# Query projection and sample cache attention placed between the key and first value products of a streaming encoder step

## The chip, the cores and the metric

The kernel runs on the 8 cores of one Trainium2 chip, four to a die (cores 0 to 3 and 4 to 7). Every core runs the same program on its own 128 prompt tokens and 8 sample tokens and exchanges nothing with the others. The metric is the device time in microseconds (us) of the slowest core. Engines are named as in the profile: PE (TensorE), PEld (its weight loads), DVE (VectorE), ACT (ScalarE), POOL (GpSimd), SP (SyncE, which here only issues DMAs).

## The reference, cut to what matters

One layer of an encoder, for a prompt of 1024 tokens and a sample of 64 tokens that has a cache of 2048 earlier keys and values. The width is 1024. Both kinds of attention read one projection, and the prompt attends to the prompt, the sample to cache and sample:

```python
n = _rms_norm(x, norm_attn_g[l])
qd, kd, vd, qs, ks_, vs = _project(n, w_in[l])           # 6 times 512 columns
# differential attention: 4 heads, two softmax maps of 64 dims each, ALiBi bias
s = jnp.einsum('bqhmd,bkhmd->bhmqk', qf, kf) * (DIFF_QK_DIM ** -0.5)
p = jax.nn.softmax(s + bias, axis=-1)
a = p[:, :, 0] - lam * p[:, :, 1]
# stick-breaking attention: 8 heads of 64 dims, strictly causal
log_keep = jnp.where(causal, jax.nn.log_sigmoid(-z), 0.0)
after = lax.cumsum(log_keep, axis=3, reverse=True) - log_keep
a = jnp.where(causal, jnp.exp(jax.nn.log_sigmoid(z) + after), 0.0)
h = x + mixed @ w_out
y = _rms_norm(h + _swiglu(h, norm_ffn_g[l], w_gate[l], w_up[l], w_down[l]), norm_final_g)
```

## The kernel before, in words

All order is written out by hand: each engine has one fixed stream of instructions, and semaphores hold them together. `keys_and_values` comes first, then `attend_and_feed`.

**Keys and values.** Every core makes all keys and values of the prompt and the sample itself (1088 tokens). Inputs and weights are split into a high and a low part, and each product is three passes (`w_hi` by `xg_hi`, `w_hi` by `xg_lo`, `w_lo` by `xg_hi`). The keys are 8 tiles (u = 0 to 7) of 8 steps k, each step 9 products of 360 or 364 columns (`keys`, L418 to L421), written to three of six PSUM banks by turns and taken out by DVE (`keys_out`). The values are 18 tiles (two halves of nine, the ninth being the 64 sample tokens), 8 steps of three 512-column products each (L493 to L495), in bank n % 6, taken out by ACT (`values_out`, L260). The 16 weight units of 512 KB come through the four slots of `ring_a`; ACT makes the high part of each (`high_w`), DVE the low (`low_w`, L309), and SP reloads a slot when its low part is made. The inverse root mean squares are spread over the partitions by PE after key tiles 3 and 4 (`spread_rstd`).

**Attention.** PE then projects the queries (8 units of `w_q`, L1406), and starts the scores of the first two heads in between. `HEADS` are 4 differential heads, the sample (`AT_SAMPLE`), and 8 stick-breaking heads. The loop over heads i runs on PE, DVE and ACT. On PE step i turns the weights of head i (`turn`, L1353) with the products with the values two groups behind (`values`, L1366, L1372, L1382), then makes the scores of the heads in `scored_at[i]` (L1333). A differential head's scores are read by DVE with the bias added (`biased_scores`, L1049, twice, one for each map), exponentiated by ACT (`exps`, L863) and combined by DVE (`second_stage`, L1089). A stick-breaking head's scores go through ACT (`keep`, L872) and then a scan and a subtraction on DVE (L1093, L1096); two such heads share one scoring. The sample's scores against the cache (`far_strip`, L1300) are made in parts of 1024 keys, 16 units of `k_cache` and later 16 of `v_cache` streaming through six slots and four pieces of `kT`. The results of the eight-token sample are joined by `join_sample` and normed by `norm_heads`.

**Output and feed-forward.** Eight units of `w_out` (L1502), 44 of gate and up (L1485, L1491), then `w_down`. SP issues all loads in one order; a load waits for its slot to come free, and the loads behind it wait too. DVE splits each feed-forward unit (L1207).

Four of PSUM's eight banks (0 to 3) take prompt scores, two (4, 5) the turned weights, two (6, 7) the results.

## Time and profile before

| | us |
|---|---|
| median of 3 timed runs | 482.88 |
| lowest and highest of them | 481.95, 516.57 |
| the profiled execution, whole | 484.68 |
| its span on the slowest core (core 7) | 482.9 |
| spans of the 8 cores, core 0 to core 7 | 479.1, 472.4, 470.6, 478.5, 475.7, 479.8, 474.3, 482.9 |

| stage on core 7 | us from the span's start |
|---|---|
| key tiles 3, 4, 5, 6, 7 end | about 72, 87, 99, 112, 124 |
| last value product ends | 223.65 |
| queries and head starts | 223.65 to 246 |
| attention, to the first output product | 246 to 344.58 |
| output projection, to the first gate product | 344.58 to 360.83 |
| gate and up | 360.83 to 439.23 |
| down and final norm | 439.23 to 482.9 |

PE is busy in 448.6 us of the span (93%), DVE in 249.2 (52%), ACT in 192.3 (40%). A busy share is an average over stages, so each stage is read by itself. Every row gives a core's granted TensorE clock (PEclk) as a share of full speed.

### The profile page before, as it was taken

The numbers are of one execution on the slowest core, as the hardware profiler recorded it, in microseconds if no ns is written. First come the engines' busy times: TensorE is split into PE (matmuls) and PEld (weight loads), VectorE is DVE, ScalarE is ACT, GpSimd is POOL, SyncE is SP. The second block draws the span as 40 slices with busy tenths as digits, with TensorE's granted clock in tenths as the row PEclk, the third lists the DMA queues.
The fourth block names the chain that finished last, engine by engine and source line by source line (L and its number), as shares of the span: only waits on it lengthen the run. The fifth ranks groups of instructions, "written<-read, shape, count | busy, mean of one in ns | idle before, by whom it ended". The sixth has DMA issues, their size and how long they took to land. (4 is left out here: it accounts for less than half of the span.)

```text
span 482.9 us, 7336 instructions; the slowest of 8 cores (470.6 to 482.9 us)
## 1 busy us (share of the span) xinstructions
PE 448.6 (93%) x3007; PEld 382.3 (79%) x3007; DVE 249.2 (52%) x410; ACT 192.3 (40%) x299; POOL 69.5 (14%) x73
## 2 busy tenths in 40 slices
PE   6897999999999999999979498799999999999993
PEld 5797999999888878887824155376998999999993
DVE  2798212722200040002453455858187999999992
ACT  4971002100111141111134455344486777777861
POOL 0457020000100000000000000000002545443000
PEclk8887989989999999999887989889989888889997
DMA  7953011121300061001997499999697899893001
GB/s 188 335 173 101 30 44 45 42 89 45 109 1 0 0 174 45 1 0 28 338 289 246 129 295 310 325 340 328 246 319 236 264 307 296 293 295 125 2 1 46
DMA packets 26657, 78.26 MB, mean 162 GB/s; under 512 B 2816, under 2 KB 5376, under 8 KB 26496
## 3 DMA queue, kind: packets, MB, share of 16 engines
q1 hardware_dynamic: 26176, 76.22, 49.3%
q0 software_dynamic: 448, 1.57, 0.9%
q8 instruction: 24, 0.39, 0.3%
q14 instruction: 9, 0.07, 0.0%
HBM read 75.66 MB, written 2.13 MB: 161 GB/s over the span
## 5 line engine op out<-in xcount | busy, mean ns | idle before, releaser
L418 PE MATMUL ps_kv<-xg_hi,w_hi 128*128 128x364 f32 (+1 forms) x192 | 67.5, 351 | 8.5 <-DVE kT L343 3.2
L419 PE MATMUL ps_kv<-xg_lo,w_hi 128*128 128x364 f32 (+1 forms) x192 | 66.4, 346 | 0.0
L1485 PE MATMUL ps_attend<-hg,ff_hi 128*128 128x272 f32 x352 | 60.4, 319 | 1.2 <-DVE hg L1212 1.2
L493 PE MATMUL ps_kv<-w_hi,xg_hi 128*128 128x512 f32 (+1 forms) x144 | 56.8, 394 | 0.0
L494 PE MATMUL ps_kv<-w_lo,xg_hi 128*128 128x512 f32 (+1 forms) x144 | 56.8, 394 | 0.0
L495 PE MATMUL ps_kv<-w_hi,xg_lo 128*128 128x512 f32 (+1 forms) x144 | 56.7, 394 | 0.0
L1485 PEld LDWEIGHTS ps_attend<-hg,ff_hi 128*128 128x128 f32 x352 | 51.5, 214 | 1.6 <-DVE hg L1212 1.4
L418 PEld LDWEIGHTS ps_kv<-xg_hi,w_hi 128*128 128x128 f32 x192 | 39.2, 204 | 10.6 <-DVE w_lo L309 3.5
L309 DVE TENSOR_TENSOR w_lo<-ring_a,w_hi 128x1024 fp32r<-128x1024 f32 (+1 forms) x16 | 21.3, 1339 | 47.8 <-ACT w_hi L236 47.6
L260 ACT ACTIVATE v<-ps_kv,rstd_col 128x512 f32<-128x512 f32 (+1 forms) x18 | 12.4, 688 | 81.5 <-PE ps_kv L495 81.5
L421 PE MATMUL ps_kv<-xg_hi,w_lo 128*128 128x364 f32 (+1 forms) x192 | 44.6, 343 | 0.0
L419 PEld LDWEIGHTS ps_kv<-xg_lo,w_hi 128*128 128x128 f32 x192 | 39.2, 204 | 0.0
L421 PEld LDWEIGHTS ps_kv<-xg_hi,w_lo 128*128 128x128 f32 x192 | 35.4, 201 | 0.0
L1207 DVE TENSOR_TENSOR ff_lo<-v,ff_hi 128x1024 bf16<-128x1024 f32 (+1 forms) x27 | 31.9, 1194 | 2.0 <-ACT ff_hi L978 2.0
L978 ACT CAST ff_hi<-v 128x1024 fp32r<-128x1024 f32 (+1 forms) x27 | 27.7, 1034 | 12.0 <-PE ps_attend L1491 11.8
L236 ACT CAST w_hi<-ring_a 128x1024 fp32r<-128x1024 f32 (+1 forms) x16 | 15.9, 1006 | 41.3 <-PE ps_kv L421 39.6
L1491 PE MATMUL ps_attend<-hg_bf,ff_lo 128*128 128x136 bf16 x352 | 31.9, 241 | 0.0
L495 PEld LDWEIGHTS ps_kv<-w_hi,xg_lo 128*128 128x128 f32 (+1 forms) x144 | 26.6, 185 | 6.7
L493 PEld LDWEIGHTS ps_kv<-w_hi,xg_hi 128*128 128x128 f32 (+1 forms) x144 | 26.6, 185 | 6.6
L494 PEld LDWEIGHTS ps_kv<-w_lo,xg_hi 128*128 128x128 f32 (+1 forms) x144 | 26.6, 185 | 6.5
L847 POOL TENSOR_TENSOR gate_in<-gate_in,rstd_row 128x136 f32<-128x136 f32 x22 | 28.4, 1294 | 8.9 <-DVE gate_in L1217 5.2
L1485 PE MATMUL ps_attend<-hidden,ff_hi 128*128 128x272 f32 x176 | 28.1, 300 | 0.0
(181 smaller groups left out, 720.3 us busy)
## 6 DMA issues: line engine op xcount, KB each, us to landing
v<-in_w_gu SPq DMA_DIRECT2D x18, 512.0 KB, 5.7
kT<-in_w_gu SPq DMA_DIRECT2D x16, 512.0 KB, 6.8
ring_a<-in_w_kv SPq DMA_DIRECT2D x14, 512.0 KB, 3.9
ring_a<-in_k_cache SPq DMA_DIRECT2D x11, 512.0 KB, 7.6
ring_a<-in_v_cache SPq DMA_DIRECT2D x8, 512.0 KB, 8.3
v<-in_x_t SPq DMA_DIRECT2D x7, 544.0 KB, 11.7
v<-in_w_down SPq DMA_DIRECT2D x7, 512.0 KB, 5.2
ring_c<-in_w_gu SPq DMA_DIRECT2D x6, 512.0 KB, 18.3
```

Of the source, the lines that this page charges most:

```text
L309: nc.vector.tensor_tensor(w_lo[:, i % WSLOTS, rest(i)], ring_a[:, i % RAW, rest(i)], w_hi[:, i % WSLOTS, rest(i)].bitcast(F32), ALU.subtra ...
L418: nc.tensor.matmul(out, w[0], xg_hi[:, k, a:a + n], start=(k == 0), stop=False)
L419: nc.tensor.matmul(out, w[0], xg_lo[:, k, a:a + n], start=False, stop=False)
L421: last = nc.tensor.matmul(ps[:, 3 * (u % 2) + c, 0:n], w[1], xg_hi[:, k, a:a + n], start=False, stop=(k == KD - 1))
L493: nc.tensor.matmul(out, x[0], w[0], start=(k == 0), stop=False)
L494: nc.tensor.matmul(out, x[0], w[1], start=False, stop=False)
L495: last = nc.tensor.matmul(out, x[1], w[0], start=False, stop=(k == KD - 1))
L847: nc.gpsimd.tensor_tensor(x, x, rstd_row[:], ALU.mult).then_inc(gate_scaled, 1)
L978: nc.scalar.copy(halves(split(ff_hi, i)), stored(i)).then_inc(ff_hi_done, 1)
L1207: nc.vector.tensor_tensor(halves(split(ff_lo, i)), stored(i), halves(split(ff_hi, i).bitcast(F32)), ALU.subtract).then_inc(ff_lo_done, 1)
L1485: nc.tensor.matmul(ps[:, bank, 0:2 * TOK], w[:, e], x[:, e], start=(begins and e == 0), stop=False)
L1491: last = nc.tensor.matmul(ps[:, bank, 0:TOK], w[:, e], x[:, e], start=False, stop=(ends and e == w.shape[1] - 1))
```

## The change

The queries and all work of the sample on its cache leave `attend_and_feed` and go into `keys_and_values`. `HEADS` loses the sample: 12 heads are left.

- The query projection (8 products of one `w_q` unit, `project_query`) stands behind steps k = 2 to 7 of key tile 4 and k = 0, 1 of tile 5. The spreads for the sample and the core's own tokens move from behind tile 4 to behind its step k = 1.
- The cache scores are made in parts of 256 keys (`score_far`, two units of `k_cache` each) behind k = 3, 5, 7 of tile 5, k = 0, 2, 4, 6 of tile 6, k = 0 of tile 7; the part of the sample's own 64 keys stands in value tile 0.
- The sample's weights are turned and multiplied with the cached values in groups of three blocks (`turn_far`, `values_far`) in value tiles 3 to 7.
- The units of `w_q`, `k_cache` and `v_cache`, the table `far`, the sample's scores and its turned weights lie in the space of `v` that holds nothing until the values are written: four slots of 512 KB. SP loads them between the weight units (`load_far`). ACT reads out value tile 0 only after the scan of the sample's scores, tile 2 only after all groups are turned and tile 4 after the last product with cached values.
- DVE and ACT do `query`, `far_scores`, `break_far`, `keep_far`, `weigh_far` and `collect_far` in between.
- In `attend_and_feed`, `near` and `stick` lie in two slots of `ring_a`, `w_out` and one feed-forward unit in `ring_c`; `lambdas`, `subln` and `pick` are loaded when the last value product is done. `finish_sample` adds the sample's own values, and ACT's `collect_sample` stands between the exponentials of head 0 and head 1.
- `scored_at` is now `{-2: [0], -1: [1], 0: [2], 1: [3], 2: [4, 5], 4: [6, 7], ...}`: a pair of stick-breaking heads is scored two heads ahead and not three. DVE takes the biased scores of step i first and then the second stage of the heads scored at i - 1.

```diff
+            def load_far(first, last):
+
+                for g in range(first, last + 1):
+                    if g >= FAR_SLOTS:
+                        sp.wait_ge(far_used, g - FAR_SLOTS + 1)
...
+                    sp.dma_start(slots[g % FAR_SLOTS], x).then_inc(far_unit_loaded[g % FAR_SLOTS], 16)
+
...
+            load_far(0, FAR_SLOTS - 1)
+            load_w(8)
+            load_w(9)
+            sp.dma_start(far, t["far"]).then_inc(far_table_loaded, 16)
+            load_w(10)
+            load_w(11)
+            load_far(FAR_SLOTS, 8)
+            load_w(12)
+            load_far(9, 16)
+            load_w(13)
+            load_far(17, 24)
...
+            def project_query(u):
+
+                wait_far(u)
...
+                if u >= 2:
+                    pe.wait_ge(q_read, u - 1)
+                for k in range(KD):
+                    last = nc.tensor.matmul(ps[:, 6 + u % 2, 0:TOK], far_unit(u, P)[:, k], t["xg_own"][:, k], start=(k == 0),
+                                            stop=(k == KD - 1))
+                last.then_inc(far_used, 1)
...
+            def score_far(b):
...
+                if b >= 2:
+                    pe.wait_ge(far_min, b - 1)
+                    pe.wait_ge(far_kept, b - 1)
+                for odd in range(2):
+                    g = G_K + 2 * b + odd
+                    if b < NB:
+                        wait_far(g)
+                    for strip in range(KD // 2):
+                        keys = far_unit(g, FAR_KEYS)[:, strip] if b < NB else kT[:, 2 * strip + odd, s["seq"]:T]
+                        last = far_strip(b, strip, odd, keys)
...
+                    if u == 4 and k >= 2:
+                        project_query(k - 2)
+                    if u == 5 and k < 2:
+                        project_query(k + 6)
+                    if u == 5 and k >= 3 and k % 2 == 1:
+                        score_far((k - 3) // 2)
+                    if u == 6 and k % 2 == 0:
+                        score_far(3 + k // 2)
+                    if u == 7 and k == 0:
+                        score_far(7)
...
+                        if n == 0 and k == 3:
...
+                            score_far(NB)
+                        if 3 <= n <= 6 and k == 1:
+                            turn_far(n - 3)
+                        if 3 <= n <= 6 and k == 5:
+                            values_far(n - 3)
+                        if n == 7 and k % 4 == 0:
+                            turn_far(4 + k // 4)
+                        if n == 7 and k % 4 == 2:
+                            values_far(4 + k // 4)
...
-            for i in range(-1, NH):
-                for head, _ in scored_at.get(i - 1, ()):
-                    if HEADS[head][0] == "s":
-                        second_stage(head)
...
+            second_stage(0)
+            sample_factors()
+            for i in range(0, NH):
+                for head in scored_at.get(i, ()):
                     if HEADS[head][0] == "d":
                         for m in range(2):
...
+                            biased_scores(head, m)
+                for head in scored_at.get(i - 1, ()):
...
+                    second_stage(head)
```

**The order on DVE at the start of attention.** `z` holds the weights of the prompt heads, `z_far` those of the sample. Before, DVE combines head 1 (its last row is the second here) and then reads a sample part and the two maps of head 2:

```order
L1085 SCALAR_TENSOR_TENSOR ratio<-row_sum,lam,inv_sum 128x1 [waits inverted]
L1089 SCALAR_TENSOR_TENSOR z<-z,ratio 128x1024 [waits ratio_done]
L1065 ISA z_far,far_low<-ps_attend,far_sb 64x1024 [waits far_loaded,unit_used]
L1065 ISA far_low 64x1
L1049 ISA z,lowest<-ps_attend,near_sb 128x1024 [waits a_turned,scored]
L1049 ISA lowest 128x1
L1052 TENSOR_SCALAR bias<-lowest 128x1 [waits biased]
L1049 ISA z,lowest<-ps_attend,near_sb 128x1024 [waits a_turned,scored]
```

Of the changed kernel, DVE from the combination of head 0 to that of head 1:

```order
L1237 SCALAR_TENSOR_TENSOR z<-z,ratio 128x1024 [waits ratio_done]
L1249 RECIPROCAL far_stats<-far_stats 64x1 [waits far_weights]
L1251 TENSOR_TENSOR far_stats<-far_stats,lam_row 64x1 [waits far_factor]
L1221 ISA z,lowest<-ps,ring_a 128x1024 [waits scored]
L1221 ISA lowest 128x1
L1224 TENSOR_SCALAR bias<-lowest 128x1 [waits biased]
L1221 ISA z,lowest<-ps,ring_a 128x1024 [waits scored]
L1221 ISA lowest 128x1
L1224 TENSOR_SCALAR bias<-lowest 128x1 [waits biased]
L1231 RECIPROCAL inv_sum<-row_sum 128x2 [waits weights]
L1233 SCALAR_TENSOR_TENSOR ratio<-row_sum,lam,inv_sum 128x1 [waits inverted]
L1237 SCALAR_TENSOR_TENSOR z<-z,ratio 128x1024 [waits ratio_done]
```

The combination of head 1 now stands behind both maps of head 2; before it stood ahead of them.

**The order on PE at the same place.** Before, from the last query unit (`xg_own`) on; the rows read the cache keys in `ring_a` and `ring_b`, turn head 0 (`ident,z`) and score head 2 (`kT,q_all`):

```order
L1406 MATMUL ps_attend<-xg_own,ring_a 128x136 x7
L1300 MATMUL ps_attend<-ring_a,q_far 32x512 [waits unit_loaded1,biased,q_read]
...
L1300 MATMUL ps_attend<-ring_a,q_far 32x512 x3
L1353 MATMUL ps_attend<-ident,z 128x128 [waits ready]
L1353 MATMUL ps_attend<-ident,z 128x128 x3
L1353 MATMUL ps_attend<-ident,z 128x128 [waits ready]
L1353 MATMUL ps_attend<-ident,z 128x128 x3
L1333 MATMUL ps_attend<-kT,q_all 128x512 [waits biased,q_made,far_kept,far_min]
```

Of the changed kernel, PE from the first prompt score on (the queries now lie in `sq_own`):

```order
L1447 MATMUL ps<-kT,sq_own 128x512 [waits q_done,v_read]
L1447 MATMUL ps<-kT,sq_own 128x512 x3
L1493 MATMUL ps<-v,a_new 32x256 [waits far_copied,v_read]
L1493 MATMUL ps<-v,a_new 32x256 x3
L1447 MATMUL ps<-kT,sq_own 128x512 [waits biased]
L1447 MATMUL ps<-kT,sq_own 128x512 x3
L1459 MATMUL ps<-ident,z 128x128 [waits ready]
L1459 MATMUL ps<-ident,z 128x128 x3
L1459 MATMUL ps<-ident,z 128x128 [waits ready]
L1459 MATMUL ps<-ident,z 128x128 x3
L1447 MATMUL ps<-kT,sq_own 128x512 [waits biased]
```

The queries and the cache scores stood between the scores of heads 0 and 1 and their turning; nothing but the four products of `finish_sample` stands there now.

**The order on PE in key tile 5.** Of the changed kernel, the end of step k = 3 and the first cache scores, which read two slots in `v`; before, the step k = 4 followed at once:

```order
L589 MATMUL ps<-xg_hi,w_lo 128x364 x2
L589 MATMUL ps<-xg_hi,w_lo 128x360
L655 MATMUL ps<-v,q_far 32x256 [waits far_unit_loaded0,q_done]
L655 MATMUL ps<-v,q_far 32x256 x3
L655 MATMUL ps<-v,q_far 32x256 [waits far_unit_loaded1]
L655 MATMUL ps<-v,q_far 32x256 x3
L586 MATMUL ps<-xg_hi,w_hi 128x364
```

Two cache units are now waited for in the midst of a key tile.

## Rows read from the trace of the kernel before

**Rows 1.** The page: PE's busy time; SP's loads of cache keys (median us to landing).

```profile
PE 448.6 (93%) x3007; PEld 382.3 (79%) x3007; DVE 249.2 (52%) x410; ACT 192.3 (40%) x299; POOL 69.5 (14%) x73
ring_a<-in_k_cache SPq DMA_DIRECT2D x11, 512.0 KB, 7.6
```

**Rows 2.** Core 7 by stretch: length, busy per engine, clock, DMA share, GB/s.

```profile
223.60:246.00 22.40, 22.01 (x145) 18.37 (x144) 9.79 (x39) 4.61 (x8) 1.11 (x2) 0.86 0.81 257
246.00:260.00 14.00, 10.17 (x40) 2.28 (x40) 6.05 (x15) 3.33 (x4) 0.00 (x0) 0.76 0.74 249
260.00:283.00 23.00, 15.38 (x92) 6.37 (x91) 9.41 (x21) 10.40 (x17) 0.00 (x0) 0.85 0.68 200
283.00:303.00 20.00, 17.43 (x185) 12.23 (x183) 14.25 (x12) 13.04 (x20) 0.00 (x0) 1.00 0.95 315
303.00:313.00 10.00, 8.25 (x64) 3.37 (x60) 8.73 (x10) 3.75 (x6) 1.04 (x1) 0.83 1.00 331
313.00:344.60 31.60, 31.56 (x218) 23.15 (x217) 19.57 (x17) 14.43 (x29) 1.01 (x1) 0.95 0.94 321
```

**Rows 3.** PE in order of time: start, length, instructions; moved work.

```profile
223.65 7.94 PE L1406 MATMUL ps_attend<-xg_own,ring_a 128*128 128x136 f32 x64
...
246.69 0.60 PE L1300 MATMUL ps_attend<-ring_a,q_far 128*32 128x512 f32 x3
...
247.12 0.60 PE L1300 MATMUL ps_attend<-ring_a,q_far 128*32 128x512 f32 x3
...
295.39 1.50 PE L1382 MATMUL ps_attend<-ring_a,aT 128*32 128x256 f32 x24
```

**Rows 4.** In order of time: prompt scores, a group turned, value products; DVE norming.

```profile
285.57 1.99 PE L1333 MATMUL ps_attend<-kT,q_all 64*128 64x512 f32 x8
287.49 0.66 PE L1353 MATMUL ps_attend<-ident,z 128*128 128x128 f32 x4
287.98 1.06 PE L1366 MATMUL ps_attend<-v,aT 128*128 128x128 f32 x8
...
339.50 0.68 DVE L1123 TENSOR_TENSOR o_d<-o_d,o_stats 8x512 f32<-8x512 f32 x1 [1.12 <-POOL o_stats L834]
```

**Rows 5.** Groups of DVE and ACT by shape: count, busy us, mean ns, idle before.

```profile
L1093 DVE TENSOR_TENSOR_SCAN z<-z,stick_sb 128x1024 f32<-128x1024 f32 x8 | 18.3, 2286 | 11.7 <-ACT z L872 11.7
L1096 DVE TENSOR_TENSOR z<-z 128x1024 f32<-128x1024 f32 x8 | 9.8, 1226 | 0.3
L1049 DVE CUSTOM_DVE_ANT_0 z<-ps_attend,near_sb 128x1024 f32<-128x1024 f32 x8 | 9.8, 1225 | 7.7 <-PE ps_attend L1333 7.7
L1089 DVE SCALAR_TENSOR_TENSOR z<-z,ratio 128x1024 f32<-128x1024 f32 x4 | 5.1, 1285 | 0.1
L863 ACT ACTIVATE z<-z,bias 128x1024 f32<-128x1024 f32 x8 | 9.2, 1150 | 20.3 <-DVE bias L1052 20.0
```

**Rows 6.** PE after a long wait, and a stretch right behind it.

```profile
277.11 1.91 PE L1300 MATMUL ps_attend<-ring_a,q_far 128*32 128x512 f32 x2 [4.45 <-DMA ring_a<-in_k_cache]
278.00:280.00 2.00, 1.81 (x6) 0.20 (x8) 0.00 (x0) 0.00 (x0) 0.00 (x0) 0.50 0.98 259
```

**Rows 7.** Dense products and DMA by stretch: core 7 (three rows), core 0 (last).

```profile
172.00:176.00 4.00, 4.00 (x20) 2.95 (x19) 3.10 (x3) 2.71 (x4) 0.00 (x0) 1.00 0.64 147
176.00:180.00 4.00, 4.00 (x18) 3.32 (x17) 0.58 (x1) 0.60 (x1) 0.00 (x0) 0.87 0.93 281
374.00:439.00 65.00, 65.00 (x599) 62.90 (x598) 64.69 (x116) 47.61 (x77) 32.18 (x39) 0.81 0.90 290
176.00:180.00 4.00, 4.00 (x20) 3.30 (x19) 0.00 (x0) 0.69 (x1) 0.00 (x0) 1.00 0.95 304
```

**Rows 8.** Spacing of key and value tiles: two key tiles taken out, a value tile.

```profile
111.82 1.42 DVE L345 TENSOR_TENSOR kT<-ps_kv,rstd 128x364 f32<-128x364 f32 x3 [9.94 <-PE ps_kv L421]
123.72 1.42 DVE L345 TENSOR_TENSOR kT<-ps_kv,rstd 128x364 f32<-128x364 f32 x3 [9.20 <-PE ps_kv L421]
146.42 0.69 ACT L260 ACTIVATE v<-ps_kv,rstd_col 128x512 f32<-128x512 f32 x1 [4.75 <-PE ps_kv L495]
```

More of the change, by code:

```diff
@@ new lines, in _ @@
+            query(6)
+            query(7)
+            nc.vector.memset(z_far[CHUNK:, LIVE:LIVE + 1], 1.0).then_inc(stick_cleared, 1)
+            dve.wait_ge(far_table_loaded, 16)
+            for b in range(3):
+                far_scores(b)
+            low_w(9)
+            keys_out(5)
+            for b in range(3, 7):
+                far_scores(b)
+            low_w(10)
+            keys_out(6)
+            far_scores(7)
+            keys_out(7)
+            low_w(11)
+            far_scores(8)
@@ new lines, in values_far @@
+            def values_far(G):
+                pe.wait_ge(far_copied, G + 1)
+                for k, b in enumerate(FAR_GROUPS[G]):
+                    if b * P < PAST:
+                        wait_far(G_V + b)
+                        for strip in range(4):
+                            rows = slice(strip * STRIP, (strip + 1) * STRIP)
+                            last = nc.tensor.matmul(ps[rows, 7, 0:2 * P], aT_far[:, G % 2, k, rows],
+                                                    far_unit(G_V + b, 2 * P)[:, strip], start=(b == 0), stop=False)
+                        last.then_inc(far_used, 1)
@@ L546, in attend_and_feed @@
     for head, j in items:
[L547 to L548 removed]
+        slots[head, j] = len(slots) % Z
     slot_user = {}
@@ L685, in attend_and_feed @@
-        for place in ahead:
-            place_of[U_FF + place - ahead[0]] = place
-        place_of[U_SPARE] = SPARE
-        cycle = [(U_VC - 1 + r) % len(first) for r in range(len(first))] + early_kv
-        for i in range(U_VC, U_FF):
-            place_of[i] = cycle[(i - U_VC) % len(cycle)]
-        unit_loaded = [sem(f"unit_loaded{r}") for r in range(len(places))]
+        kT_flat, v_blocks = kT.rearrange("p k n -> p (k n)"), v.rearrange("p (b n) -> p b n", n=UNIT)
+        EARLY = HEADS_D
@@ new lines, in attend_and_feed @@
+        A_NEAR, A_STICK, A_OUT = 0, 1, 2
+        K_FIRST = 4
+        V_LAST = K_FIRST + K_PLACES
+        V_DIFF = V_LAST + 1
+        V_STICK = V_DIFF + (NT - 1) // 2
+        C_FIRST = V_STICK + (NT - 1) // 2
+        places = [ring_a[:, r] for r in range(4)]
+        places += [kT_flat[:, r * UNIT:(r + 1) * UNIT] for r in range(K_PLACES)]
+        places += [v[:, (NT - 1) * UNIT:NT * UNIT]]
+        places += [v_blocks[:, b:b + 2, half * HALF:(half + 1) * HALF] for half in range(2) for b in range(0, NT - 1, 2)]
@@ L783, in score_made @@
         def score_made(n):
-            head, j = items[n]
-            if HEADS[head][0] == "sample" and SAMPLE_PARTS[j][0] < PAST:
-                return unit_used, U_KC + sum(SAMPLE_PARTS[j]) // BANK * (KD // 2)
-            return scored, sum(not (HEADS[h][0] == "sample" and SAMPLE_PARTS[b][0] < PAST) for h, b in items[:n + 1])
+            return scored, n + 1
         def tile_scored(u):
-            return score_made(max(n for n, (head, _) in enumerate(items) if head != AT_SAMPLE and key_tile(head) == u))
+            return score_made(max(n for n, (head, _) in enumerate(items) if key_tile(head) == u))
         @block.sync
         def _(sp):
+            sp.wait_ge(t["w_lo_done"], 2 * KD - 3 + A_NEAR)
+            sp.dma_start(near, t["near"]).then_inc(near_loaded, 16)
+            sp.wait_ge(t["w_lo_done"], 2 * KD - 3 + A_STICK)
+            sp.dma_start(stick, t["stick"]).then_inc(stick_loaded, 16)
+            sp.wait_ge(t["v_done"], NV)
+            sp.dma_start(lam_in[:], t["lambdas"].rearrange("a n -> (a n)").partition_broadcast(P)).then_inc(lam_loaded, 16)
+            sp.dma_start(sub[:], t["subln"].partition_broadcast(P)).then_inc(lam_loaded, 16)
+            sp.dma_start(picked[:], t["pick"]).then_inc(picked_loaded, 16)
             for i in range(NU):
@@ L1296, in _ @@
         def _(pe):
-            def far_strip(out, strip, odd, keys):
-                rows = slice(strip * STRIP, (strip + 1) * STRIP)
-                return nc.tensor.matmul(out[rows], q_far[:, 2 * strip + odd, rows], keys, start=(odd == 0), stop=(odd == 1))
             def item_freed_if_any(n):
@@ L1414, in _, with finish_sample @@
-            pe.wait_ge(q_read, KD)
+                if blocks[-1] == final:
+                    last.then_inc(o_done, 1)
+                else:
+                    last.then_inc(a_used, 1)
+            def finish_sample():
+                for strip in range(4):
+                    rows = slice(strip * STRIP, (strip + 1) * STRIP)
+                    at = (NT - 1) * UNIT + strip * 2 * P
+                    last = nc.tensor.matmul(ps[rows, 7, 0:2 * P], a_new[0:DEC, rows], v[0:DEC, at:at + 2 * P], start=False,
+                                            stop=True)
+                last.then_inc(far_done, 1)
```

693 lines of the change are left out of this document (335 added, 358 removed).

## The prediction

> **What bounds the kernel now.** I read the spans of the cores first, then PE's work in order of time to cut the span into stages, then the busy time of each engine by stretch, and last the granted clock by stretch on cores of both dies. PE is busy 93% of the span [rows 1], so a change gains only what it takes out of PE's stream or out of its waits. The waits stand in one place. From the last value product (223.65) to the first output product (344.58) core 7 takes 120.9 us. PE is idle in some 16 of them, nearly all between 246 and 313, and in three of the six stretches the granted clock is only 0.76 to 0.85 [rows 2]. The longest idle time is a wait for cache keys, 4.45 us, and behind it the clock stands at 0.50, the lower of the two levels (1.2 GHz) [rows 6]. So PE's own work there at full clock is less than the 105 us that it shows busy, and the change must be judged by what is left when the cache work is out. In the key and value stage PE has no idle time at all, a dense stretch shows 4.00 busy of 4.00 [rows 7], and DVE and ACT have long gaps between their tiles [rows 8]. Whatever is put there lengthens it one for one on PE and is free on the others.
>
> **The work that is moved.** Queries: 64 records in 7.94 us are four units, 1.99 each, eight are 15.9 us. Cache scores: four strips of 32 rows run side by side, and four records of 512 columns follow the last four after 0.43 us; there are 64 such records, 6.9 us; the new form has twice the records at half the columns, so I price it the same, and 1.0 us for the sample's own 64 keys. Cached values: 24 records in 1.50 us are three blocks, 16 blocks some 7.5 us [rows 3]. Turning: four blocks in 0.5 us from one start to the next [rows 4], 17 blocks 2.1 us. **33 us** in all are added to the key and value stage; the bounds are 31 (records overlap a little more) and 37 (half-width records each cost 0.1 us more than their columns).
>
> **Waits in the key and value stage.** A key tile takes 11.9 us (keys are taken out at 111.82 and at 123.72), a step k 1.49; a value tile takes 0.69 + 4.75 = 5.44 us [rows 8]. Queries need one 512 KB unit in 1.49 + 1.99 = 3.5 us, 150 GB/s. Cache scores need two units in two steps and 0.9 us, 1 MB in 3.9 us or 270 GB/s; the queue delivers 331 GB/s when it is never idle [rows 2], and a unit lands in 7.6 us [rows 1]. Four slots hold two parts, so that is tight but enough, but for one place. SP issues everything in one order, and `load_w(13)` stands ahead of `load_far(17)` and waits for the low part of unit 9. ACT can make its high part only when key tile 5 is done, and DVE its low part 1 to 2.5 us later. Part 4 of the scores wants unit 17 some 6 us after the end of tile 5, and it lands 10 to 11 us after it: 3 to 4 us of waiting on PE at full clock, less if the products run slower. Everything behind it in SP's queue (units 18 and 19) is late by the same, not by more. Cached values need 1.5 MB in a value tile with its added 1.9 us, 205 GB/s, which is no strain. On DVE the queries and scores find gaps of 9 to 10 us in each key tile [rows 8]. ACT collects all six groups ahead of reading out value tile 2, and PE needs that bank again only in tile 8, two us after; I price it at nothing and 1 us as the upper bound. I take **1 us** for all waits, bounds 0 and 8.
>
> **The clock in that stage.** Dense products without DMA traffic are granted 1.00 on all cores. When four weight units come at 171 to 182, core 7 still has 1.00 from 172 to 176, falls to 0.87 from 176 to 180 (part of it at 0.81), while core 0 on the other die keeps 1.00 under the same load; from 374 to 439, with 290 GB/s beside dense products, core 7 has 0.81 throughout [rows 7]. The change puts 21 MB of traffic beside dense products: 150 GB/s for the queries, near 230 from key tile 5 to 7, near 205 in value tiles 3 to 7. At full clock some 60 and 37 us of PE work lie beside the two streams (queries to cache keys, cached values); I leave 12 us out for the starts, since the burst began at 1.00, and count 85. If core 7's die is at 0.81 in all of it, it costs 85/0.81 - 85 = 20 us; if the traffic must be as dense as 290 GB/s, nothing. I take **16 us**, nearer the upper end, since a burst with a mean of 147 and 281 GB/s was enough to lower it.
>
> The Trainium skill (TensorE: Matmul & The Clock Gate, Seeing it yourself) says that a die whose cores run dense matmuls is held at 13/16 of its clock while that load lasts. The trace agrees on the level, 0.81, but not on the cause, since the same dense products have 1.00 where no data moves [rows 7]. By the page both kernels would run the stage at 0.81, the 33 us would become 41, and the term would be 8 instead of 16.
>
> **The attention stage that is left.** What PE keeps: per differential head 2.0 us of scores and two groups of 0.5 + 0.9, 4.8; per pair of stick-breaking heads 2.0 + 4 x 1.5 = 8.0 [rows 4]; with the joins 55 us. The question is what it waits for. DVE takes 1.4 us for a map (1.225 and two short instructions), 1.7 for a combination, 3.5 for a scan and subtraction [rows 5]. In DVE's new order head i + 1 is combined behind the two maps of head i + 2, and PE scores head i + 2 only after it has turned head i. So the two engines take turns: scores 2.0, maps 2.8, combination 1.7, turning and values 2.8, 9.3 us for a head of which PE works 4.8. Before, two heads were combined before PE turned the first, and queries and cache scores filled the time in front of it.
>
> From the last value product: scores of head 0 to 2.0, its maps to 4.8, scores of head 1 (which need the same banks) to 6.8, maps to 9.6, lambda and combination to 11.7. Head 0 is turned and head 2 scored to 14.7; head 1 is ready at 19.2; step 1 to 24.0; head 2 is ready at 28.5; step 2 to 33.3; step 3 with the join to 38.1; step 4 to 40.9. Then PE waits for DVE's copy behind the scans of heads 4 and 5 (two of 3.5 from 34.3, and 0.7: 42.0), scores to 44.0, step 5 to 47.0. DVE norms the sample until 46.1 (four instructions of 0.68 and 1.1 of waiting for POOL [rows 4]), so head 6 is ready at 49.6; steps 6 and 7 to 57.6. The prompt's norm to 57.3 puts head 8 at 60.8; steps 8 and 9 to 68.8; head 10 is ready at 70.3; the last steps and groups end at **79.4**. The first stage of a pair was taken as 1.0 us on ACT, by the nearest row, 1.15 [rows 5]. The small waits for `lambdas` and for ACT's `collect_sample` lie inside these gaps; if `lambdas` lands later than 5 us after the last value product, each us is added.
>
> PE is idle for 4.9, 4.5 and 4.5 us in it, as long as the wait behind which the clock stood at 0.50 [rows 6]. The work behind the three is 3.0 + 4.8 + 4.8 us; doubled wholly it adds 12.6, not at all 0. I take **6**. Attention: 85.4 us, bounds 76 and 92, against 120.9.
>
> **The sum.** 33 + 1 + 16 - (120.9 - 85.4) = +14.5 us. Output projection and feed-forward have the same instructions, and DVE bounds gate and up (64.69 busy of 65.00 [rows 7]) in both, so they add nothing. On the profiled span of 482.9 this gives 497.4, on its whole time of 484.68 it gives 499.2; the median of the runs shown, 482.88, lies 1.8 below that, so by it **497**.
>
> **The rivals.** (a) *The clock holds in the key and value stage.* Core 0's row speaks for it, core 7's against it. Then the waits are 3 us: 33 + 3 - 35.5 gives 483; with PE at the upper level in attention too, 477. (b) *The clock follows dense products alone,* as the page has it: 33 + 1 + 8 - 35.5 gives 489; the 1.00 of [rows 7] is against it. (c) *Faster:* DVE and PE overlap in attention after all, so that PE waits only for the start: 11.7 + 55 = 67, and no clock term: 33 + 3 - 54 gives 465. It decides as soon as attention falls below 120.9 - 33 - 3 - 9.7 = 75 us; against it is the order of DVE, where maps stand ahead of the combination. (d) *Both stages go badly:* 0.81 all through (20), half clock behind every wait (12.6), cache units late by 8: 33 + 8 + 20 - 29 gives 515. (e) *The change doesn't shorten attention much,* since the cache waits are replaced by longer ones for `lambdas` or `near`: attention above 92, over 505. `near` waits only for a weight slot that is free by value tile 9, so this is thin.
>
> **How the numbers follow.** My forecast (0.81 on one die for most of the traffic, attention in turns) has 0.52, its own range 488 to 508. (a) has 0.24, (b) 0.04, (c) 0.09, (d) and (e) together 0.11. About 2% is what a measurement of this kernel can tell from no change, so 473.2 and 492.5 are the bounds. Faster: (c) and the lowest end of (a), 0.12. Within: the rest of (a), (b) and the lower end of the forecast, 0.32. Slower: 0.56. The range of 8 in 10 reaches into (a) and (d): 476 to 511.
>
> **What would show it.** In the changed profile the last value product should end near 223.65 + 50 = 274 us on core 7 and near 260 on core 0; the granted clock should read 0.81 on cores 4 to 7 from key tile 4 to 7 and in value tiles 3 to 7. The time from there to the first output product should be 80 to 90 us on every core, with waits of 4 to 5 us for DVE's combination before heads 0, 1 and 2 are turned, and 0.50 shown behind them. PE should wait some us for a unit of `k_cache` in key tile 6. I am wrong if the values end by 262, or if attention takes under 75.

## The result and the profile after

The changed kernel takes 496.4 us (median of 4 runs, 494.4 to 496.6) beside 482.9 us for the kernel before (median of 4). The ratio is 1.028, with a 95% interval of 1.024 to 1.031, so it is slower. The profiled execution took 496.23 us, its slowest core a span of 494.4. That core is now core 6; before it was core 7 with 482.9. In some executions of these kernels a pair of cores or a die has a lower clock and the time is several per cent longer (516.57 us once for the kernel before, 497.2 to 498.0 us in three of the five executions of the experiment with added traffic below, where it is open whether the traffic makes them more frequent); the ratios and comparisons leave them out.

The spans and clocks by core, three of the eight:

```profile
core 0: 482.9 us, clock 0.942
...
core 6: 494.4 us, clock 0.925
core 7: 486.6 us, clock 0.929
```

The first line of the page for PE and the loads of cache keys, which answer to [rows 1]: PE has the same work (2.4 us less busy time) in a longer span, and a cache unit lands in 5.1 us instead of 7.6.

```profile
PE 446.2 (90%) x3071; PEld 384.4 (78%) x3071; DVE 249.2 (50%) x421; ACT 191.8 (39%) x305; POOL 69.9 (14%) x74
...
v<-in_k_cache SPq DMA_DIRECT2D x16, 512.0 KB, 5.1
```

The span falls into three stages: keys and values, attention, and the rest. The first border is the first product behind the last value product (a query product, L1406, before; the first score of the prompt, L1447, after), the second is the first output product. The columns give the first border before and after and the length of the two later stages after, on each core in us:

| core | values done, before | after | added | attention after | rest after |
|---|---|---|---|---|---|
| 0 | 220.4 | 256.2 | 35.8 | 88.0 | 138.7 |
| 2 | 219.8 | 264.5 | 44.7 | 86.1 | 138.7 |
| 6 | 222.5 | 264.8 | 42.2 | 88.9 | 140.7 |
| 7 | 223.7 | 260.3 | 36.6 | 87.7 | 138.6 |

From core 7 before to core 6 after the 11.5 us of the spans are +41.1 up to the end of the values, 120.9 - 88.9 = -32.0 in attention, and +2.4 behind it.

**Keys and values.** Core 6 by stretch (length, busy time of PE, weight loads, DVE, ACT and POOL, granted clock, DMA share, GB/s), from key tile 4 to key tile 6:

```profile
92.00:96.00 4.00, 4.00 (x27) 4.00 (x27) 1.91 (x6) 0.00 (x0) 0.00 (x0) 0.81 0.41 131
...
108.00:112.00 4.00, 4.00 (x35) 3.18 (x34) 0.42 (x2) 0.38 (x1) 0.00 (x0) 1.00 0.91 317
...
120.00:124.00 4.00, 4.00 (x35) 3.18 (x34) 2.95 (x6) 1.08 (x2) 0.00 (x0) 1.00 0.67 194
124.00:128.00 4.00, 1.61 (x15) 0.90 (x13) 0.00 (x0) 0.00 (x0) 0.00 (x0) 1.00 0.83 278
128.00:132.00 4.00, 2.44 (x13) 1.81 (x14) 0.49 (x2) 0.38 (x1) 0.00 (x0) 0.73 1.00 369
132.00:136.00 4.00, 4.00 (x31) 3.19 (x31) 0.04 (x1) 0.04 (x1) 0.00 (x0) 0.84 0.36 129
```

The clock is at 1.00 at 317 GB/s. It is at 0.81 to 0.85 from 88 to 104, on cores 6 and 7 alone, at 0 to 186 GB/s (core 2 has 1.00 at the same 131), and it is low again behind the one long wait. That wait, and what SP waited for ahead of it, from 76 to 135 and (last line) from 112 to 124 (us in total, times, longest):

```profile
PE ps L655 <- DMA v<-in_k_cache: 3.9, 1, 3.9
```

```profile
SPq L222 <- PE ps L648: 20.7, 7, 4.4
SPq L222 <- PE ps L655: 14.9, 5, 4.4
SPq L195 <- DVE w_lo L417: 11.4, 3, 6.7
...
SPq L195 <- DVE w_lo L417: 2.8, 1, 2.8
```

SP stood up to 6.7 us at a weight unit (L195), with cache units behind it that had free slots. Ahead of the unit that PE waited for it stood 2.8 us, at `load_w(13)`, and then issued four cache units in a row.

**Attention.** PE on core 6 in order of time, from the last value product on, which answers to [rows 3] and [rows 4]:

```profile
264.75 1.99 PE L1447 MATMUL ps<-kT,sq_own 64*128 64x512 f32 x8
...
269.59 3.62 PE L1447 MATMUL ps<-kT,sq_own 64*128 64x512 f32 x8 [2.28 <-DVE lowest L1221]
278.31 1.97 PE L1459 MATMUL ps<-ident,z 128*128 128x128 f32 x8 [5.10 <-DVE z L1237]
280.21 3.58 PE L1447 MATMUL ps<-kT,sq_own 64*128 64x512 f32 x8
288.29 1.12 PE L1459 MATMUL ps<-ident,z 128*128 128x128 f32 x4 [4.51 <-DVE z L1237]
289.20 1.91 PE L1475 MATMUL ps<-v,aT 128*128 128x128 f32 x8
...
300.12 0.79 PE L1459 MATMUL ps<-ident,z 128*128 128x128 f32 x4 [4.51 <-DVE z L1237]
```

The same scores take 1.99 us at full clock and 3.62 or 3.58 behind a wait; a group of value products takes 1.06 [rows 4] and 1.91. Eight turned blocks take 1.90 from their start to the next start, twice the 0.5 for four of [rows 4]. Three waits for DVE's combination stand ahead of heads 0, 1 and 2.

### The profile page after: what moved, and what is told of

The parts are those of the page before. It is cut to its first block and busy times, and to the rows that moved or that the text cites. A ratio compares the mean times of both kernels' runs of the same rounds, so it can differ in the third digit from the quotient of the medians.

```text
span 494.4 us, 7504 instructions; the slowest of 8 cores (482.9 to 494.4 us)
## 1 busy us (share of the span) xinstructions
PE 446.2 (90%) x3071; PEld 384.4 (78%) x3071; DVE 249.2 (50%) x421; ACT 191.8 (39%) x305; POOL 69.9 (14%) x74
## 5 line engine op out<-in xcount | busy, mean ns | idle before, releaser
L586 PE MATMUL ps<-xg_hi,w_hi 128*128 128x364 f32 (+1 forms) x192 | 69.1, 360 | 9.3 <-DVE w_lo L422 3.4
L587 PE MATMUL ps<-xg_lo,w_hi 128*128 128x364 f32 (+1 forms) x192 | 66.3, 345 | 0.0
L1573 PE MATMUL ps<-hg,ff_hi 128*128 128x272 f32 x352 | 58.9, 313 | 1.2 <-DVE hg L1351 1.2
L744 PE MATMUL ps<-w_hi,xg_hi 128*128 128x512 f32 (+1 forms) x144 | 57.5, 399 | 0.0
L746 PE MATMUL ps<-w_hi,xg_lo 128*128 128x512 f32 (+1 forms) x144 | 56.2, 390 | 0.0
L745 PE MATMUL ps<-w_lo,xg_hi 128*128 128x512 f32 (+1 forms) x144 | 56.2, 390 | 0.0
L1573 PEld LDWEIGHTS ps<-hg,ff_hi 128*128 128x128 f32 x352 | 50.0, 205 | 1.5 <-DVE hg L1351 1.4
L586 PEld LDWEIGHTS ps<-xg_hi,w_hi 128*128 128x128 f32 x192 | 39.1, 204 | 14.5 <-issue 5.7
L589 PE MATMUL ps<-xg_hi,w_lo 128*128 128x364 f32 (+1 forms) x192 | 44.7, 344 | 0.0
L587 PEld LDWEIGHTS ps<-xg_lo,w_hi 128*128 128x128 f32 x192 | 39.2, 204 | 0.0
L1459 PE MATMUL ps<-ident,z 128*128 128x128 f32 x96 | 18.1, 322 | 20.2 <-DVE z L1237 14.1
L589 PEld LDWEIGHTS ps<-xg_hi,w_lo 128*128 128x128 f32 x192 | 35.7, 203 | 0.0
```

The costliest lines, as they stand in the source:

```text
L586: nc.tensor.matmul(out, w[0], xg_hi[:, k, a:a + n], start=(k == 0), stop=False)
L587: nc.tensor.matmul(out, w[0], xg_lo[:, k, a:a + n], start=False, stop=False)
L589: last = nc.tensor.matmul(ps[:, 3 * (u % 2) + c, 0:n], w[1], xg_hi[:, k, a:a + n], start=False, stop=(k == KD - 1))
L744: nc.tensor.matmul(out, x[0], w[0], start=(k == 0), stop=False)
L745: nc.tensor.matmul(out, x[0], w[1], start=False, stop=False)
L746: last = nc.tensor.matmul(out, x[1], w[0], start=False, stop=(k == KD - 1))
```

## The experiments

My theory after the result: the moved work costs its whole PE time; SP's order makes the cache keys late, and the clock falls behind that wait; in attention PE and DVE take turns. The rival for the first stage is the prediction's own clock step (traffic lowers the clock of one die), and for attention that DVE's whole work bounds it.

The first four edits ran on a second chip. There the kernel before takes 505.2 us and the changed kernel itself was not run, so these times are compared only with that. The other eight ran on chips where the kernel before takes 482.9 and 482.3.

**DVE: combinations ahead of maps.**

```
 for i in range(0, NH):
+    for head in scored_at.get(i - 1, ()): second_stage(head)
     for head in scored_at.get(i, ()): the two biased_scores(head, m)
-    for head in scored_at.get(i - 1, ()): second_stage(head)
```

> Edit: on DVE the combination of head i + 1 stands ahead of the two maps of head i + 2. Theory (PE and DVE take turns in the attention stage, as the prediction has it): the waits of 4.51 and 4.51 us in front of heads 1 and 2 of core 6 go, since the combinations of heads 1 and 2 could start at 281.9 and 287.9 by ACT's exponentials, before PE is done with the head in front; the wait of 5.10 in front of head 0 stays. That is 9.0 us, and up to 3 more where PE no longer works at half clock behind them: 484 to 488 us, attention 75 to 80 us. Rival (DVE's whole work bounds the stage, so the stick-breaking heads give the gain back): the waits in front of heads 4 and 6 grow by what the first ones lose, 492 to 496 us.

506.4 us, ratio to before 1.002. The expected figure was meant for the other kind of chip, so the time is judged by the repeat below. Attention already takes 75.5 to 78.7 us on the eight cores, as the theory has it. The clock is the news here. Core 0 and core 2 of the same execution, keys and first values:

```profile
76.00:104.00 28.00, 28.00 (x210) 27.91 (x209) 11.94 (x33) 2.60 (x3) 0.00 (x0) 1.00 0.44 150
...
76.00:104.00 28.00, 28.00 (x175) 27.51 (x174) 10.62 (x24) 3.09 (x6) 0.00 (x0) 0.81 0.36 128
```

Cores 0, 1, 6 and 7 have 1.00, cores 2 to 5 have 0.81, under the same program. The traffic of the cores does not tell them apart: core 0 has more of it and the higher clock.

**SP: cache units ahead of weight units.**

```
-            load_far(FAR_SLOTS, 8)
-            load_w(12)
-            load_far(9, 16)
-            load_w(13)
-            load_far(17, 24)
+            load_far(FAR_SLOTS, 24)
+            load_w(12)
+            load_w(13)
```

> Edit: SP issues all units of queries and cache keys (and the first of cache values) ahead of the weight units 12 and 13. Theory (the weight unit ahead in SP's order makes the cache keys late, not the supply): the wait of 3.9 us for k_cache on cores 2, 5 and 6 goes, and with it the 0.50 to 0.84 behind it (1.7 us on core 6): 490 to 492 us. Rival (the supply is too small at 1 MB in 3.9 us): the wait moves to a later unit and the time stays at 495 to 497 us.

514.9 us, ratio 1.020 (1.013 to 1.026) on the second chip. Its trace has no wait for cache keys over 0.4 us left. The time says little without the changed kernel beside it; it is repeated below.

**No cache traffic.**

```
+                    rows = P if g < G_K else 8
-                    sp.dma_start(slots[g % FAR_SLOTS], x)
+                    sp.dma_start(slots[g % FAR_SLOTS][0:rows], x[0:rows])
```

> Edit: of every k_cache and v_cache unit only 8 of 128 partitions are loaded (32 KB instead of 512), all products stay, so the cache part is computed on old data. Theory (traffic beside the dense products does not lower the granted clock, only a wait does): key tile 5 to the last value product reads 1.00 on all cores, the wait for k_cache may go or stay by SP's order alone, 489 to 493 us; the stretch of 0.82 on cores 6 and 7 from 88 to 104, which lies before the cache units, stays. Rival (the prediction's step: traffic holds one die at 0.81 for most of 85 us): 475 to 480 us.

513.2 us, ratio 1.017 (1.011 to 1.022), 1.7 us below the edit before. Cores 0 and 6 of it, from 104 to 120:

```profile
104.00:120.00 16.00, 16.00 (x107) 15.02 (x106) 4.56 (x16) 1.73 (x3) 0.00 (x0) 0.81 0.13 44
...
104.00:120.00 16.00, 16.00 (x134) 12.73 (x133) 4.17 (x11) 2.56 (x5) 0.00 (x0) 1.00 0.10 21
```

0.81 with next to no traffic, on a chip where most cores read it up to 180 us or longer in each of the four kernels. So there the level needs no such traffic. The Trainium skill (TensorE: Matmul & The Clock Gate, Seeing it yourself) has a die at 13/16 once a third core on it runs dense products. The level agrees, 0.81, but not its spread: cores 6 and 7 have 1.00 beside cores 4 and 5 of the same die at 0.81. My expectation of 1.00 on all cores failed, and the rival's gain did not come either.

**Thin queries.**

```
-                for k in range(KD): the product of part k, summed
+                the product of part 0 alone (start=True, stop=True)
```

> Edit: each query tile is made with 1 of its 8 products, the loads of w_q stay, so the queries are not the reference's. 56 products of 0.249 us less are 13.9 us at full clock. Theory (the 0.82 of cores 6 and 7 from 88 to 104 comes from the fp32 query products between the keys, as the same products had 0.81 alone in the kernel before): that stretch reads 1.00 and core 6 gains 13.9 + 2.9, 479 to 481 us. Rival (it comes from the traffic): it stays at 0.82 and the time is 482 to 484 us. A few us of waiting for w_q units (512 KB in 1.7 us) may take the place of the products in either.

506.1 us, ratio 1.004 (1.000 to 1.007). The 0.81 stayed on this chip; neither expectation can be told by it. The edit is repeated on another chip below.

**The changed kernel again.** No edit.

> Edit: none, the changed kernel once more, so that the other edits can be compared with it on their own chip; the four edits before ran on a chip where the kernel before took 505.2 us and the granted clock was 0.81 from 76 to 180 us on most cores. Theory (the cost is added work in the key and value stage, less what attention saves): on a chip with a lower clock there the moved work costs 33/0.81 = 41 instead of 33 us, so the difference to the kernel before is 10 to 16 us on either kind of chip, ratio 1.02 to 1.03. Rival (on such a chip the change costs nothing, since queries ran at 0.81 before as well): ratio within 1.01.

494.4 us, ratio 1.027 (1.021 to 1.033), on another chip, where the kernel before has its 482.9. The result stands. The slowest core is 3 here, 495.3. Cores 0 and 3, their waits for cache keys:

```profile
PE ps L655 <- DMA v<-in_k_cache: 1.5, 1, 1.5
...
PE ps L655 <- DMA v<-in_k_cache: 5.4, 2, 4.7
```

Core 3, the stretch with that wait in it:

```profile
124.00:132.00 8.00, 3.35 (x23) 1.83 (x22) 0.48 (x2) 0.38 (x1) 0.00 (x0) 0.70 0.98 317
```

Every core has 1.00 from 76 to 256 us but for the stretch behind such a wait. Attention takes 86.2 to 89.0 us. The slowest core is the one that waited longest for keys. What the change costs on a chip with a low clock was not measured with this kernel; the edit of SP's order has the same ratio on both kinds, 1.020 and 1.016 with intervals that overlap.

**Three edits together**: the order on DVE, the order on SP, and on ACT `collect_sample` behind the exponentials of head 1 (`if i == FIRST + 1` for `if i == FIRST`).

> Edit: three together: combinations ahead of maps on DVE (as in the first edit), ACT's collect of the sample's sums behind the exponentials of head 1 instead of ahead of them, and all query and cache-key units ahead of weight units 12 and 13 on SP. Theory (turns in attention, 9.0 us, and a wait by SP's order, 3.9 us with 1.7 behind it): 12 to 15 us below the unchanged changed kernel on the same chip, so level with the kernel before. Rival (the wait for k_cache is one of supply): 8 to 10 us below.

479.7 us, 14.7 below the changed kernel on the same chip; ratio to the kernel before 0.994 (0.991 to 0.997). PE on core 6:

```profile
268.03 1.97 PE L1457 MATMUL ps<-ident,z 128*128 128x128 f32 x8 [5.10 <-DVE z L1235]
...
272.90 0.66 PE L1457 MATMUL ps<-ident,z 128*128 128x128 f32 x4
...
278.93 0.66 PE L1457 MATMUL ps<-ident,z 128*128 128x128 f32 x4 [1.23 <-DVE z L1235]
...
284.70 0.66 PE L1457 MATMUL ps<-ident,z 128*128 128x128 f32 x4 [0.98 <-DVE z L1235]
```

The wait ahead of head 0 is the same 5.10, those ahead of heads 1 and 2 are 0 and 1.23, and the groups behind them take 0.66 instead of 1.12: full clock.

**The start of attention drawn together.** `score(0)` stands ahead of the last value tile, the lambdas go into the room of `q_far` while the values run, and the maps of head 1 stand ahead of the lambdas on DVE.

> Edit: as the one before, and the start of attention drawn together: the scores of head 0 stand ahead of the last value tile, the lambdas are loaded into the room of the sample's queries while the values run, and DVE makes the maps of head 1 ahead of the lambdas. Theory (the chain from the last value product to head 0's combination, 13.6 us on core 6, is what PE waits for): 2.0 us of scores and 1.5 of lambdas less, 3 to 5 us below the edit before. Rival (PE's work bounds attention once the turns are gone): 0 to 1 us below it.

480.7 us, no gain over the edit before (ratio to before 0.996, 0.993 to 0.999): the theory's figure missed. DVE and PE on core 6:

```profile
263.05 1.22 DVE L1231 CUSTOM_DVE_ANT_0 z<-ps,ring_a 128x1024 f32<-128x1024 f32 x1 [1.95 <-PE ps L1459]
```

```profile
269.06 1.97 PE L1471 MATMUL ps<-ident,z 128*128 128x128 f32 x8 [6.02 <-DVE z L1247]
```

DVE stood idle for 1.95 us ahead of head 1's maps, in which it could have done the lambdas; now they stand behind the maps, and the combination is late by 0.9: the wait grew from 5.10 to 6.02. And the 2.0 us of head 0's scores were counted twice. Put ahead of the last value tile they push its products back by as much; DVE may write maps only when the last of these is done, and what PE does before that in either order takes the same time. What the edit does give is that the lambdas no longer land late. In the edit before, core 0 waited 8.9 us ahead of head 0 where the others waited 5.1 to 6.4; here all eight have 6.0.

**The kernel before with traffic.** 24 units loaded beside its key products, into the room of value tiles 5 to 8, and read by nothing.

```
+            load_extra(0, 8)
+            for i in range(8, 12):
+                load_w(i)
+                load_extra(4 * i - 24, 4 * i - 20)
```

> Edit of the kernel before: 24 further units of 512 KB (12.6 MB) are loaded into the unused room of value tiles 5 to 8 while keys 4 to 7 are multiplied, and nothing reads them. Theory (traffic beside dense products does not change the granted clock): 0 to 2 us over the kernel before, and the clock from 76 to 125 us is the same as without them on the same kind of chip. Rival (the prediction's step, one die at 0.81 in the traffic): 8 to 11 us over it on a chip that grants 1.00 there otherwise.

480.0 and 481.9 us, where the kernel before has 478.5 to 484.2. Core 0:

```profile
80.00:84.00 4.00, 4.00 (x26) 4.00 (x25) 0.00 (x0) 0.00 (x0) 0.00 (x0) 1.00 1.01 391
...
96.00:100.00 4.00, 4.00 (x26) 4.00 (x25) 2.03 (x4) 1.05 (x1) 0.00 (x0) 1.00 1.01 414
```

Dense fp32r products beside 391 and 414 GB/s keep 1.00; all eight cores have it from 76 to 125 us, with peaks of 321 to 414 GB/s. On this chip the prediction's clock step does not hold. It also had less behind it than [rows 7] suggest. Core 7 of the kernel before:

```profile
128.00:130.00 2.00, 2.00 (x11) 1.65 (x9) 0.00 (x0) 0.42 (x1) 0.00 (x0) 1.00 0.96 340
...
132.00:134.00 2.00, 2.00 (x10) 1.64 (x9) 0.00 (x0) 0.00 (x0) 0.00 (x0) 0.81 0.00 0
```

It reads 1.00 beside 340 GB/s and 0.81 with none, so the prediction's premise, that dense products without traffic have 1.00 on all cores, did not hold there. The low stretches of that die come within some us behind a burst; whether a burst brings them, on that chip, is open.

**DVE's order alone, again.**

> Edit: the order of combinations and maps on DVE alone, the first experiment once more, now on a chip whose keys and values may run at 1.00, to part its gain from that of SP's order. Theory (turns): attention from 88 to 78 us on every core, 484 to 487 us where the kernel before takes 482.9, and the waits for k_cache and the clock behind them unchanged. Rival (most of the 14.7 us of the three edits together came from the key and value stage): 490 us or more.

484.0 us, ratio 1.004 (1.002 to 1.006); attention takes 76.4 to 78.5 us on the eight cores. Core 0's waits:

```profile
PE ps L1459 <- DVE z L1237: 7.2, 3, 5.2
...
PE ps L655 <- DMA v<-in_k_cache: 4.1, 1, 4.1
```

14.1 us of waiting for combinations have become 7.2, the wait for keys is untouched. 10.4 us below the repeat of the changed kernel (ratio 1.004 for 1.027; the two chips' kernels before differ by 0.5 us) for one exchange of two blocks, as the theory of turns has it, and DVE's whole work is the same.

**SP's order alone, again.**

> Edit: SP's order alone, the second experiment once more. Theory (a weight unit ahead makes the keys late; the core that waits longest is the slowest, 5.4 us and a half clock behind it on core 3 of the repeated run): no wait for k_cache over 1 us on any core, spans of the cores closer together, 488 to 491 us. Rival (supply): a wait of the same length stands elsewhere, 494 us or more.

488.7 us, ratio 1.016 (1.012 to 1.021), 5.7 below the changed kernel. Core 7's waits:

```profile
PE ps L1457 <- DVE z L1235: 14.2, 3, 5.2
...
PE ps L653 <- DMA v<-in_k_cache: 1.2, 2, 0.7
```

Core 1 in the stretch where core 3 above had 0.70:

```profile
124.00:132.00 8.00, 8.00 (x71) 6.45 (x60) 0.97 (x4) 0.76 (x2) 0.00 (x0) 1.00 0.87 272
```

No wait of PE for a loaded unit is over 1 us in this stage, and the clock is 1.00 on all cores from 76 to 250. The supply was enough. 10.4 and 5.7 add up to 16.1, close to the 14.7 of the three together. The exchange on ACT shows no gain: the waits for combinations are 7.3 us with it and 7.2 without.

This run has neither a long wait nor a low clock, so it gives the price of the moved work itself. The copies of key tile 3 on core 2, before and here:

```profile
70.88 1.42 DVE L343 COPY kT<-ps_kv 128x364 f32<-128x364 f32 x3 [5.45 <-PE ps_kv L421]
...
69.86 1.42 DVE L449 COPY kT<-ps 128x364 f32<-128x364 f32 x3 [5.45 <-PE ps L587]
```

From there to the end of the values it is 148.9 us before (219.78) and 185.2 here (255.09): the moved work is 36.3 us, not 33. Core 0, two steps of a key tile and a part of the cache scores:

```profile
107.58 0.43 PE L584 MATMUL ps<-xg_hi,w_hi 128*128 128x364 f32 x1
...
110.76 1.07 PE L653 MATMUL ps<-v,q_far 128*32 128x256 f32 x16
111.76 0.43 PE L584 MATMUL ps<-xg_hi,w_hi 128*128 128x364 f32 x1
```

4.18 us less two steps of 1.49 is 1.2 us for a part, 9.6 for eight, where the prediction has 6.9.

**A version that beats both kernels.** The three edits, the early scores of head 0 and early lambdas with the lambdas ahead of head 1's maps again, and:

```
-        scored_at[head - 2] = [head, head + 1]
+        scored_at[head - 2 if head < HEADS_D + 4 else head - 3] = [head, head + 1]
```

with the norm of the sample's heads, and the end of the prompt's, moved behind late scans.

> Edit: the three edits together, scores of head 0 ahead of the last value tile and early lambdas (but DVE makes the maps of head 1 behind the lambdas again, since the other order left DVE idle 1.95 us ahead of them and cost 0.9), the stick-breaking pairs 8, 9 and 10, 11 scored one head earlier, and the norm of the sample's heads behind the last scans. Theory (a chain of scores, sigmoid and scan, not DVE's whole work, makes the waits of 1.48 and 1.48 us in front of heads 8 and 10): 3 us from them and 2 to 3 from the start, 474 to 477 us. Rival (DVE's whole work bounds the middle of attention): the waits move to head 9 or to the end, 478 to 480 us.

473.8 us, ratio to the kernel before 0.981 (0.977 to 0.984). PE on core 7, ahead of heads 0, 10 and 11:

```profile
270.10 1.97 PE L1477 MATMUL ps<-ident,z 128*128 128x128 f32 x8 [5.14 <-DVE z L1246]
...
319.19 0.66 PE L1477 MATMUL ps<-ident,z 128*128 128x128 f32 x4 [0.64 <-DVE z L1253]
...
323.25 0.66 PE L1477 MATMUL ps<-ident,z 128*128 128x128 f32 x4 [0.20 <-DVE z L1253]
```

This is 1.9% faster than the kernel before, clear of the noise. Attention takes 328.4 - 260.1 = 68.3 us on this core, 70.3 with the scores ahead of the last tile, beside 76 to 80 with the three edits. The waits for scans are 1.4 us in all instead of 5.7, and those ahead of heads 6 and 8 are gone. DVE's whole work is nearly the same, so it did not bound the stage. The wait ahead of head 6 lay behind the sample's norm, which was moved; the one ahead of head 8 behind scores that now come a step earlier. That each was cured by its own edit is argued, not shown: the parts were not run one by one.

**Thin queries on the three edits.**

> Edit: the three edits together (479.7 us), and each query tile made with 1 of its 8 products, so that the queries are not the reference's; loads stay. Theory (moved work costs its full PE time, one for one): 56 x 0.249 = 13.9 us less, 465 to 467 us. Rival (the w_q units, 512 KB in 1.7 us instead of 3.5, become the bound): waits for w_q of several us, 468 to 473 us.

470.4 us, 9.3 less for 13.9 us of products, ratio to before 0.975 (0.970 to 0.979): above the theory's range, and in the rival's, but without its mechanism, as there is no wait for `w_q`. On cores 0 and 7 the values end 13.1 and 13.2 us earlier, so the products cost nearly their full time; on core 6 only 8.7. On the slowest core, 5, they end 12.3 earlier, but attention takes 2.4 us more and the stages behind it 143.0 us instead of 137.1, with the clock at 0.80 from 345 to 365. In the key tiles the clock is low as well, core 0 and (last) core 7:

```profile
84.00:88.00 4.00, 4.00 (x27) 4.00 (x26) 3.81 (x10) 0.00 (x0) 0.00 (x0) 1.00 0.91 259
88.00:92.00 4.00, 4.00 (x28) 4.00 (x26) 3.92 (x8) 2.34 (x2) 0.00 (x0) 0.91 1.01 310
92.00:96.00 4.00, 4.00 (x28) 3.61 (x31) 1.40 (x8) 0.00 (x0) 0.00 (x0) 0.81 0.93 304
...
96.00:100.00 4.00, 4.00 (x30) 3.52 (x33) 0.42 (x2) 0.30 (x1) 0.00 (x0) 0.81 0.72 263
```

All eight cores read 0.82 to 0.87 from 88 to 96, cores 4 to 7 stay at 0.81 or 0.82 up to 104 (core 6: 16 us at 0.82, 2.9 us), where the three other kernels on this chip have 1.00. PE, DVE and the DMA engines were all nearly full just before. Neither expectation named this. That the edit brings it is not shown: cores 6 and 7 of the changed kernel read the same 0.81 with DVE half idle and at most 186 GB/s. Its cause stays open.

## Why the time came out as predicted, and what did not

The predicted time, 497, lies 0.6 us from the median, and the direction rests on what the runs show: the moved work costs its whole PE time, and attention gives only part of it back because PE and DVE take turns. The closeness is luck. The largest wrong term, the clock, was made up by four terms that were too small.

1. **The moved work, 33 us: short by 3.** Both kernels at 1.00 and without a long wait give 36.3 us, near the upper bound of 37. The largest mis-sized part is the cache scores, 9.6 us instead of 6.9: records of half the columns cost more than half. On core 6, from the copies of key tile 3 (71.61) to the end of the values it took 193.1 us; core 7 before took 151.3, of which 2.4 were its own low clock, since cores at 1.00 took 148.9. Of the 41.8 between them 3.9 are the wait and 4.6 the clock after (16 us at 0.82 cost 2.9, and 0.73 and 0.84 in eight us cost 1.7); with the 2.4 that leaves 35.7.
2. **Waits in that stage, 1 us: too small.** The place was right (part 4 of the cache scores, behind `load_w(13)`), and the wait was the 3 to 4 us that the text named before it took 1: 3.9 on core 6, 5.4 on the slowest core of the repeat. The step that failed is the choice of 1 out of 3 to 4. It also had no price for the clock behind the wait, 1.7 us here, although [rows 6] shows the same thing and the attention part priced it.
3. **The clock beside traffic, 16 us: wrong.** This is the step that failed by its mechanism: "if core 7's die is at 0.81 in all of it". It rested on one fall from 1.00 to 0.87 in [rows 7], four weight units beside dense products. In the changed kernel 317 GB/s go beside products at 1.00, and the kernel before keeps it at 414 on another chip. The low clock that there was, 4.6 us, is 1.7 behind the wait and 2.9 on two cores at 0 to 186 GB/s, which is not explained; and the kernel before had paid 2.4 on core 7, so the term is 2.2. By the prediction's own mark (wrong if the values end by 262; 274 on core 7) the values ended at 260.3 on core 7, and at 264.8 on core 6.
4. **Attention, 85.4 us: right in kind, short by 3.5.** The waits are 5.10, 4.51 and 4.51 where the walk had 4.9, 4.5 and 4.5. The half clock was put at 6. From the rows above and the groups between them it costs 1.6 on each of two scores, 0.9 on head 0's turned blocks, 2.6 on head 1's groups and about 1.8 on head 2's, 8.5; the scores of head 1, which stand behind a wait of 2.28, were not in the list. 86 to 89 us on all cores.
5. **Which core.** The sum took core 7's 120.9 us of attention as the base. The other cores had 112.5 to 119.4, so they gained only 25 to 32, and the slowest core changed to one that had waited for keys: core 6 went from 474.3 to 494.4 us. The forecast compared one core with itself.
6. **Output and feed-forward, +0:** 138.3 on core 7 before, 140.7 on core 6 after. It takes 137.7 to 141.0 us on the cores before and 138.3 to 141.1 after, so little or nothing was added; the 2.4 come from comparing two cores.

In terms: 33 + 1 + 16 - 35.5 + 0 = 14.5 was forecast, and 35.7 + 3.9 + 2.2 - 32.0 + 2.4 = 12.2 was found, less 0.7 for where key tile 3 ended. Too much for the clock (13.8) was made up by too little for the moved work, waits, attention and the rest (2.7 + 2.9 + 3.5 + 2.4). Rival (a), that the clock holds, had the mechanism right and its price, on the spans, 11 us too low. Rival (b), the clock by dense products alone, comes nearest to the second chip, where it is at 0.81 with and without traffic, though not on every core; on the chip of the result it is not so. Rival (c), overlap of DVE and PE, is what one exchange on DVE opens: with it and SP's order the move pays after all, by 0.6%.

## What to carry to other kernels

Work moved out of a stage with waits into one without costs all of its time, so the gain is only in the waits it leaves behind: write down the order of the two engines that are left there, and look at what stands ahead of the instruction that the other one waits for. Here one exchange on DVE was worth 10.4 us and one on SP 5.7, and the move lost 13.4 without them. A transfer queue in program order needs its entries sorted by when they can start, and a sum over stages must be made for every core, since the slowest one can change. And a clock that was seen to fall once is a range, not a term.

## What the hardware showed that was not expected

- The granted clock in the same stage of the same program differs by chip and by pairs of cores: 1.00 on all eight cores of one chip, 0.81 on most of another (kernel before 505.2 instead of 482.9 us), and there 1.00 on cores 0, 1, 6 and 7 beside 0.81 on cores 2 to 5. For the two edits run on both kinds of chip the ratio to the kernel before was nearly the same (1.004 and 1.002, 1.016 and 1.020); the times were 22 and 26 us apart.
- DMA traffic of up to 414 GB/s beside dense products went with a clock of 1.00 on all eight cores. Where the first stage is otherwise at 1.00, 0.81 to 0.87 was seen for some us with DVE and DMA nearly full (eight cores, thin queries), with DVE half idle (cores 6 and 7 of the changed kernel) and at a moment without traffic (core 7 before); its cause stays open.
- The clock was found low again behind waits as short as 2.28 us when PE had little work around them: scores of 1.99 us took 3.62, 1.8 times as long.
